# A depthwise convolution moved from shifted vector taps to a four-phase block form on TensorE

**Profiler page.** How to read it: one execution, slowest core, us unless ns; L and a number is a source line. 1 busy time by engine, 2 the same in 40 slices (tenths; PEclk the granted TensorE clock), 3 DMA queues, 4 the chain that set the end, 5 groups by cost and what they waited for, 6 DMA issues and landing times.

```text
span 2659.8 us, 36980 instructions
## 1 busy us (share of the span) xinstructions
PE 2456.7 (92%) x14763; PEld 2355.2 (89%) x14763; DVE 1350.2 (51%) x1238; ACT 524.4 (20%) x923; POOL 769.0 (29%) x400
## 2 busy tenths in 40 slices
PE   3999995799999999999989989889999999999996
PEld 3988884699999999999989967689999999999996
DVE  3688887644443344444364656644444443344444
ACT  2322222321101101110120057512111101101113
POOL 1132220422333333333323123322333333333320
PEclk9999897799999999999999979988999999999998
DMA  4200000111111111111111020011111111111111
GB/s 123 73 24 24 24 24 2 47 39 40 48 47 40 47 47 47 43 44 47 47 32 40 17 60 1 9 32 40 41 48 47 47 47 40 47 47 47 44 35 70
DMA packets 156782, 110.93 MB, mean 42 GB/s; under 512 B 6488, under 2 KB 142056, under 8 KB 156600
## 3 DMA queue, kind: packets, MB, share of 16 engines
q1 hardware_dynamic: 155504, 103.10, 14.9%
q10 hardware_dynamic: 1219, 7.01, 0.9%
HBM read 105.20 MB, written 8.10 MB: 43 GB/s over the span
## 4 chain that ended last, share of the span: by engine, by line
PE 82%; DVE 9%; issue 3%; ACT 3%; DMA 1%; ACTq 1%; DVEq 0%; POOL 0%
PE PS L1427 53%; PE PS L1445 15%; PE PS L1540 5%; DVE CONV L793 2%; PE PS L1318 2%; PE PS L1479 2%; PE PS L1349 2%; PE PS L1321 1%; DVE X L694 1%; DMA WK<-in_state_conv 1%; ACT WK L1176 1%; DVE WK L889 1%; PE PS L1596 1%; PE PS L1562 1%; DVE WK L667 1%
## 5 line engine op out<-in xcount | busy, mean ns | idle before, releaser
L1427 PE MATMUL PS<-H,W 128*128 128x344 f32 x9504 | 1531.3, 323 | 49.3 <-DVE H L869 21.9
L1427 PEld LDWEIGHTS PS<-H,W 128*128 128x128 f32 x9504 | 1517.7, 190 | 55.9 <-issue 41.2
L451 POOL CAST W<-RAW 128x1024 fp32r<-128x1024 f32 x176 | 193.2, 1097 | 1571.1 <-issue 763.7
L1445 PE MATMUL PS<-MID,W 128*128 128x344 f32 x3168 | 513.7, 323 | 20.4 <-DVE X L694 10.5
L1445 PEld LDWEIGHTS PS<-MID,W 128*128 128x128 f32 x3168 | 504.5, 190 | 26.9 <-DVE X L694 16.5
L453 POOL TENSOR_TENSOR W<-RAW,W 128x1024 fp32r<-128x1024 f32 x176 | 476.7, 2709 | 14.1
L694 DVE TENSOR_TENSOR X<-PS,X 128x1032 f32<-128x1032 f32 (+1 forms) x184 | 226.2, 1230 | 231.2 <-PE PS L1445 183.4
L793 DVE SCALAR_TENSOR_TENSOR CONV<-WK,PAR,CONV 128x1024 f32 (+1 forms) x152 | 224.2, 1475 | 18.0 <-DVE CONV L793 2.1
L913 DVE TENSOR_TENSOR WK<-PS,WK 128x1032 f32<-128x1032 f32 x44 | 54.2, 1233 | 300.0 <-PE PS L1427 297.7
L1183 ACT ACTIVATE MID<-WK 128x1032 fp32r<-128x1032 f32 x44 | 47.0, 1069 | 678.2 <-DVE WK L915 678.2
L889 DVE TENSOR_TENSOR WK<-PS,WK 128x1032 f32<-128x1032 f32 x44 | 54.3, 1233 | 223.9 <-PE PS L1427 223.8
(11 more groups left out here) (178 smaller groups left out, 1530.4 us busy)
## 6 DMA issues: line engine op xcount, KB each, us to landing
RAW<-in_ffn_w_in SPq DMA_DIRECT2D x176, 256.0 KB, 3.8
RAW<-in_ffn_w_down SPq DMA_DIRECT2D x88, 256.0 KB, 3.7
RAW<-in_conv_w_pw SPq DMA_DIRECT2D x48, 256.0 KB, 4.0
RAW<-in_attn_w_qkv SPq DMA_DIRECT2D x24, 256.0 KB, 3.8
XIN<-in_x_prompt SPq DMA_DIRECT2D x8, 512.0 KB, 11.1
RAW<-in_attn_w_o SPq DMA_DIRECT2D x32, 128.0 KB, 2.8
out_y_prompt<-YOUT SPq DMA_DIRECT2D x8, 512.0 KB
WK<-in_const_rope ACTq DMA_DIRECT2D x1, 1032.0 KB, 5.3
```

Source lines behind the costliest of these rows:

```text
L451: nc.gpsimd.tensor_copy(W[:, slot, 0, :], RAW[:, slot, :]).then_inc(s_hi, hi.up())
L1427: last = matmul(PS[:, 3 * side + c, 0:CH], W[:, slot, wp, k * P:(k + 1) * P], H[:, hp, k, c * CH:(c + 1) * CH], start=(k == 0 and q == 0), ...
L1445: last = matmul(PS[:, 3 * side + c, 0:CH], W[:, slot, wp, t * BANK + m * P:t * BANK + (m + 1) * P], MID[:, t, hp, c * CH:(c + 1) * CH], st ...
```

**Old kernel.**

- median of 3 runs: 2662.21 us (2658.35 to 2663.65)
- the profiled execution: 2661.61 us, span 2659.8 us
- PE busy: 2456.7 us (92%)
- DVE, ACT, POOL busy: 1350.2, 524.4, 769.0 us
- convolution stage, from the first `last_taps` to the end of the last gate dense: 106.76 to 397.24 us
- last taps and LayerNorm, to the steady part of w_pw2: 397.24 to 490.89 us
- the rest of w_pw2: 490.89 to 580.33 us
- FFN, attention, FFN, output: 580.33 to 2659.8 us

**Computes.**

```
a   = h @ w_pw1 + b_pw1                        # (T, 2048)
glu = a[..., :1024] * sigmoid(a[..., 1024:])   # value half, gate half
full = concatenate([hist, glu], axis=1)        # 30 rows of history, zero for the prompt
c   = silu(layernorm(causal_dwconv31(full, w_dw) + b_dw))   # 31 taps per channel
out = c @ w_pw2 + b_pw2;   x = x + out
```

**Modification.** The 31 taps go to PE altogether, in another form. A tile of 128 channels is cut into four groups of 32 (`PCH`). The prompt's columns are taken modulo 4 (`NPH` phases). For a group, the 128 partitions of `PB` hold 4 phases x 32 channels, 256 columns each, and the convolution is nine lag matrices (`NLAG`) of 128 x 128, block-diagonal in the channels, applied at nine column offsets: 4 groups x 9 lags x 3 passes = 108 matmuls of 256 columns for a tile (`convolve`). The 66 matmuls of 512 columns, the 19 DVE taps, ACT's tap 0 and the 176 small ACT diagonals of the stage go.

- GLU high and low parts are written phase by phase (a stride of four floats in `GL`) into `GS`, and 16 DMAs on SP's queue bring them into `PB` (`relay_in`).
- DVE builds the two parts of a group's lag matrices from a table and a block-diagonal of ones: eight products of 1152 columns a tile into two buffers `EB` (`expand`).
- ACT takes each group's 256 columns out of PSUM with the bias, and 16 DMAs on ACT's queue bring them to `CONV` (`take_conv`); of the last tile half go on SP's queue.
- The table `COEF` is cleared by POOL and filled by 32 ACT instructions at the start; DVE splits it (`lag_tables`).
- `EB`, `PB`, the low table and a scratch lie over `X`, so SP stores `X` to DRAM (4.2 MB) after it is made and loads it back after the last convolution.
- The gate dense comes first, then the value dense; the convolution of tile i comes after both denses of tile i+1.
- LayerNorm: tile 0's mean over its 128 channels (`M0`) is subtracted from every tile, POOL adds the tiles and their squares (ACT) as they come, PE adds the last tile's part itself, and the variance is taken as mean of squares less square of mean on 9 columns of `TOK`; the scale is broadcast like the other norms'. DVE centres and scales all tiles, POOL none.
- The first two w_pw2 tiles are computed together, k-tile by k-tile (`dense_pair`).

PE around the first tile, before: the value dense of tile 1 ends the first row, then the taps of tile 0, then the gate dense.

The diff, cut to its core:

```
+            def relay_in(i):
+                sp.wait_ge(s_gs, i + 1)
+                for g in range(NGR):
+                    if i > 0:
+                        sp.wait_ge(s_td, NGR * (i - 1) + g + 1)
+                    for r in range(NPH):
+                        dst = PB[r * PCH:(r + 1) * PCH, :, g, PAD:PAD + SPP].bitcast(F32)
+                        src = GS[g * PCH:(g + 1) * PCH, :, (NPH - 1 - r) * SPP:(NPH - r) * SPP].bitcast(F32)
+                        sp.dma_start(dst, src).then_inc(s_in[g], 16)
...
+            load(halves(w_pw1, D), 0)
+            load(halves(w_pw1, 0), 1)
...
+            sp.dma_start(XD, X[:, :, :]).then_inc(s_spill, 16)
+            load(halves(w_pw1, P + D), 0)
+            load(halves(w_pw1, P), 1)
+            for i in range(KT):
+                load(halves(w_pw1, (i + 2) * P + D) if i + 2 < KT else halves(w_pw2, (i + 2 - KT) * 2 * P), 0)
+                relay_in(i)
+                if i + 2 < KT:
+                    load(halves(w_pw1, (i + 2) * P), 1)
...
+            last_rows_out()
+            sp.wait_ge(s_td, NGR * KT)
+            sp.dma_start(X[:, :, :], XD).then_inc(s_back, 16)
...
             split(0, 32, True)
+            pool.wait_ge(s_raw[1], raw[1].next(32))
+            pool.wait_ge(s_td, NGR * (KT - 2) + 1)
+            started.n += 1
+            halve(1)
             add_conv(KT - 2)
...
+            def expand(i, g):
+                e = i * NGR + g
+                if e >= 2:
+                    dve.wait_ge(s_td, e - 1)
+                ones = BD.unsqueeze(1).broadcast_to((P, LCOL, PCH))
+                for part, lags in ((0, COEF), (1, COEFL)):
+                    last = v.tensor_tensor(EB[:, e % 2, part, :, :], ones,
+                                           lags[:, e, :].unsqueeze(2).broadcast_to((P, LCOL, PCH)), ALU.mult)
+                last.then_inc(s_eb, 1)
...
+            def take_conv(i):
+                for g in range(NGR):
+                    act.wait_ge(s_td, NGR * i + g + 1)
+                    F_(CP[:, g, :], PS[:, 6 + g % 2, (g // 2) * SPP:(g // 2 + 1) * SPP], ACT.Identity,
+                       bias=BDW4[:, NGR * i + g:NGR * i + g + 1]).then_inc(s_ev, 1)
+                    act.wait_ge(s_ev, NGR * i + g + 1)
+                    for r in range(NPH if i < KT - 1 else NPH // 2):
+                        q = NPH - 1 - r
+                        act.dma_start(conv_rows(i, g, q), CP[q * PCH:(q + 1) * PCH, g, :]).then_inc(s_out, 16)
...
+            def convolve():
+                for g in range(NGR):
+                    if ev.due(1):
+                        pe.wait_ge(s_ev, ev.at(1))
+                    ev.n += 1
+                    pe.wait_ge(s_eb, eb.next())
+                    pe.wait_ge(s_in[g], inn[g].next(16 * NPH))
+                    for j in range(NLAG):
+                        for q, (wp, gp) in enumerate(PASSES):
+                            last = matmul(PS[:, 6 + g % 2, (g // 2) * SPP:(g // 2 + 1) * SPP],
...
             dense(0, 0)
-            last_taps()
             dense(1, 1)
+            convolve()
...
+            pe.wait_ge(s_cs, 2 * (KT - 1))
+            column_sums(3, ACC, True, False)
+            column_sums(4, ACC2, True, False)
+            mean_sums(ACC, True, False)
+            pe.wait_ge(s_d, KT)
+            column_sums(3, CONV[:, KT - 1, :], False, True).then_inc(s_ln, 1)
+            mean_sums(CONV[:, KT - 1, :], False, True).then_inc(s_ln, 1)
+            pe.wait_ge(s_sqc, KT)
+            column_sums(4, SQC, False, True).then_inc(s_ln, 1)
...
+            dense_pair()
```

More of the change, by code:

```diff
@@ L27 @@
 HIST = CW - 1
-NT = 11
-NLATE = 3
-NTA = 7
+NPH = 4
+PCH = P // NPH
+TPP = T // NPH
+SPP = SEQ // NPH
+NLAG = 9
+LCOL = NPH * NLAG
+PAD = NLAG - 1
+NGR = P // PCH
 K_TILE = (6, 0)
@@ L796, in finish_tile @@
[L796 to L809 removed]
+            GL, TA, TG, SIG = (WK[:, k, 0:T] for k in (4, 2, 3, 5))
@@ L843, in _ @@
-            conv_tile(KT - 1)
-            dve.wait_ge(s_td, td.next())
-            finish_tile(KT - 1)
-            MU = TG[:, 0:T]
-            dve.wait_ge(s_sum, sums.next())
-            v.tensor_scalar(chunks(MU), side(0), 1.0 / D, None, ALU.mult).then_inc(s_v, own.up())
-            dve.wait_ge(s_v, own.at())
-            cen = Count()
-            with turns(dve, 0, KT, {cen: 1}) as i:
-                c = tile(CONV, i)
-                v.tensor_tensor(c, c, MU, ALU.subtract).then_inc(s_conv, cen.up())
@@ L1133, in _ @@
-            with turns(act, 0, KT - 1, {pr: 2, sig: 1, glu: 1, tap0: 1, gh: 1, diag: 2, td: 1}) as i:
-                conv_act(i)
-                act.wait_ge(s_td, td.next())
-                diagonals(i + 1, DIAGA, 0)
-            conv_act(KT - 1)
-            acc.n += 1
-            sums.n += 1
-            cen, sqd = Count(), Count()
-            for m in range(KT):
-                act.wait_ge(s_conv, cen.next())
-                if m >= 2:
-                    act.wait_ge(s_sqd, sqd.next())
-                F_(LNSQ[m % 2], tile(CONV, m), ACT.Square).then_inc(s_sq, sq.up())
@@ L1147, in _ @@
-            act.wait_ge(s_sqd, sqd.next(2))
-            F_(chunks(RS), PS[:, 0:3, 0:CH], ACT.Sqrt, scale=1.0 / D, bias=EPSC[:, :]).then_inc(s_root, root.up())
+            act.wait_ge(s_cz, 1)
+            for blk in range(NPH):
+                for a_ in range(NGR):
+                    to, of = slice(blk * PCH, (blk + 1) * PCH), slice(a_ * PCH, (a_ + 1) * PCH)
+                    lags = COEF[to].rearrange("p (m a) k -> p m a k", a=NGR)[:, :, a_, blk + 2:blk + 2 + CW]
+                    F_(lags, PAR[of, :, R_DW:R_DW + CW], ACT.Copy)
+                    last = F_(BDW4[to, :].rearrange("p (m a) -> p m a", a=NGR)[:, :, a_:a_ + 1],
+                              PAR[of, :, R_BDW:R_BDW + 1], ACT.Copy)
@@ L1565, in _, with column_sums, mean_sums @@
-            dense(0, 0, wait_h=True)
-            dense(1, 1)
+                convolve()
+            convolve()
+            def column_sums(bank, src, first, last):
+                for b in range(NB + 1):
+                    n = P if b < NB else NS
+                    mm_ = matmul(PS[0:n, bank, b:b + 1], src[:, b * P:b * P + n], ONES[:, 0:1], start=first and b == 0, stop=last,
+                                 skip_group_check=True)
+                return mm_
+            def mean_sums(src, first, last):
+                for c in range(NCH):
+                    mm_ = matmul(PS[:, c, 0:CH], ONES, src[:, c * CH:(c + 1) * CH], start=first, stop=last,
+                                 skip_group_check=True)
+                return mm_
```

406 lines of the change are left out of this document (246 added, 160 removed).

**Estimate beforehand.** TensorE was taken as the bound, with 82% of the chain of waits. From 2661.6 us, 63.4 less in the loop and 17.4 less in the tail gave 2581 us; within 12 us had chance 0.50, range 2566 to 2608.

**After the run.** Change in run time: -3.0%.

The changed kernel takes **2579.76 us** (median of 4 runs, 2576.99 to 2585.69), beside 2660.37 (2658.35 to 2663.65) for the kernel before on the same chip: a ratio of 0.9699, 95% interval 0.9678 to 0.972. The forecast was 2581. A second series of five runs gave 2581.14 and 0.9703 (0.9689 to 0.9718). The profiled execution has a span of 2578.6 us.

A forecast was written before the change was run, and what follows sets the result against it.

The forecast's parts named there:

- sums: Tail, after tile 7's convolution: PE's single-column sums of 3.31 us and sums by ones of 3.77, in all 20.8 us.
- pair: Tail, first two w_pw2 tiles: DVE paces the k-tiles, the eighth ready after 20.1 us, PE through after 26.4.
- The reading of the chain: Kernel before: 82% of the chain of waits is PE, 9% DVE, the latter almost wholly in the convolution stage.
- The loop: Tiles' denses and convolutions: cycle 22.9 + 12.7 = 35.6 us, last dense ending at 333.8 instead of 397.24, 63.4 us less.
- rival (b): Convolution on PE: a narrow matmul is no cheaper than the dense's, 2616 us; (a) and this in full, chance 0.10.
- (a): Loop: DVE's pairs set PE's pace, 2621 us, at half that excess 2601; milder form 0.22, in full with rival (b) 0.10.
- The relays: Loop's row DMAs: 0.27 to 0.60 us an issue, landed at 21 after the value dense, next scaling at 24.2; hidden.
- Rival (d): SP's queue holds each relay until it lands, so the kernel ends slower, 2701 us; this or another such cost, chance 0.04.
- The start: Before the first convolution: store of X, some 14 us, and table work hidden; tile 1's value dense ends at 118.2.
- The tail: From the last dense to the six denses' end: 35 + 20.8 + 13 + 26.4 + 1.9 + 68.6 = 165.7 against 183.1, 17.4 us less.
- Rival (c): Tail: no collision, 7 us less in tiles 6 and 7, sums by ones 4 less; 2570 us, chance 0.12 (below 2569).
- The stride: High part, low part, silu at a stride of four floats: priced contiguous, 1.27 and 1.25 us; double price gives 2584.

The follow-up runs named there:

- two_passes: Changed kernel without the third of the convolution's three matmul passes (weights' low part), 36 of 108 narrow matmuls a tile fewer: 2572.78 us, cycle 33.59 us.
- relays_out_on_sp: Changed kernel with each tile's 16 row transfers out issued by SP after the next tile's 16 in, not by ACT after each group: 2614.05 us.
- no_phases: Changed kernel with high part, low part and silu reading and writing columns in order instead of by phase, so other values are convolved: 2583.43 us.
- filled: Changed kernel plus 84 unused matmuls in two PE waits of the tail, 40 ahead of tile 7's third group, 44 ahead of the pair: 2579.82 us.
- both2: Changed kernel with POOL's split after tile 6's additions, last pairs before tile 6's shift, ACT's square behind tile 7's first eviction: 2570.47 us; repeat 2571.76.

**Why the prediction was right, step by step.**

| step | predicted | measured |
|---|---|---|
| first convolution starts | 118.2 | 117.63 |
| 108 narrow matmuls | 12.7 | 274.38 - 261.59 = 12.8 |
| cycle | 35.6 | 35.52 |
| convolution of tile 6 starts (end of last dense) | 333.8 | 332.62 |
| from there: tile 6's convolution ends | 16.6 | 18.3 |
| tile 7's convolution after that | 18.4 | 20.8 |
| sums | 20.8 | 14.7 |
| to the first k-tile of the pair | 13 | 13.2 |
| pair | 26.4 | 26.0 |
| wait for the split weights | 1.9 | 2.5 |
| six denses | 68.6 | 70.0 |
| the whole tail | 165.7 | 498.14 - 332.62 = 165.5 |

**The reading of the chain** that the prediction starts from was wrong, without harm to the sum. DVE's 9% does not lie "almost wholly in the convolution stage": of some 246 us on the chain of before, 27 lie ahead of 106.76, 43 between 106.76 and 397.24, 68 in the stretch up to 490.89, and 109 behind 580.33, where nothing was touched. No term of the sum rests on it.

**The loop** was right in each term. The price of a narrow matmul, taken from the attention scores, was 0.119 us for 0.118, which removes rival (b). Tile 0's mean took 1.88 us of the 2 taken; its rows by themselves give 1.7, not the 1.9 worked out from them. A pair's product cost 1.36 and 1.35 us as the low part's row said, so (a) did not come; two_passes shows how near it was. That POOL is idle during the convolution was a reading of the order, and relays_out_on_sp shows it to be the step on which the steady loop rests.

**The relays** were right in outcome and wrong in size. I took 0.27 to 0.6 us an issue; ACT took 0.61 (2.44 for four) and SP 0.64 (10.28 for 16). The data land 2.1 us after an issue, so the last one at 283.03 + 2.1 = 285.1, 23.5 us after the dense, not 21; the scaling that overwrites its source starts at 285.94. The slack was 0.8 us and not 3.2. Rival (d), a queue that holds each relay until it lands, is excluded by the same rows. What my list of costs lacked is the cost that relays_out_on_sp found: not the queue's time but what comes due behind a late row.

**The start** was hidden as said: the store of X landed after 13.0 us (14 predicted), the load back after 15.1, both far ahead of use.

**The tail** came out within 0.2 us by luck: errors cancelled, and one of the prediction's own signs of being wrong, sums far from 21 us, did come. The turns of DVE and POOL in tiles 6 and 7 happened where the prediction put them, but cost 4.1 us more: DVE's strided low part took 4.10 us beside POOL, tile 6's rows landed later (shift at 357.51, 24.9 after the last dense, not 20.6), and after a wait PE ran groups at part clock (81 matmuls in 11.39 us for 9.7, 54 in 8.35 for 6.4). The sums were priced at half clock throughout and ran at it only in part: 1.96, 3.19, 3.81, 2.3, 2.0 and 1.97 us, 6.1 less than the term; no_phases took 19.0 us for the same sums, near the price that I took. The pair is paced by DVE as predicted, and filled shows that the clock has no part in it. The six denses took 1.4 us more than their term, at a granted clock of 0.98. Rival (c), a tail without collisions, was a real 7 us and more, as both2 shows, but it had to be made.

**The stride.** The low part and ACT's high part took 1.99 and 2.07 us, the silu 2.27, for the 1.27 and 1.25 taken. The page "SBUF — State Buffer" of the Trainium skill, section "Door 1: The DMA port swizzle", says that an access that enters a new 16-byte line is penalised, and yet gives 4 fp32 as how far one can stride for free; the trace agrees with the first, with 2.07 against 1.06 us for 1024 floats on ACT, and a stride of four floats was not free here. The 2584 worked out from a double price did not come, but not because the stride was free: in the tail the first silu took 1.0 us more, tile 6's wait 0.7 and the pair 0.75, and the shorter sums covered them.

**What to carry to other kernels.**

Ask of each transfer what work comes due when it lands and beside what that work then runs: moving the row transfers to a queue with room cost 34 us, half of it because POOL's additions and split slid under DVE's products, the rest at two places that waited for the rows themselves. Waits in a tail come in layers: two of them removed singly gave nothing, together 3.5 us, and reading who released the next one (POOL, held by ACT's square) gave 6 more. Where a kernel's untouched rest scatters by 7 us, judge an edit at the first instruction behind it and not by the total.

**What was not expected of the hardware.**

- Sums over single columns can run into the slow clock with no wait ahead of it. In the changed kernel 18 matmuls of one column took 1.96 us, the next 18, with no wait between, 3.19, and six of 344 columns after them 3.81, where 2.00 is what they take at full clock. The next 18 took 2.07 to 3.53 in the ten profiles that began the sums at full clock, and in relays_out_on_sp no fall came at all, at 353 to 460 GB/s of transfers, so heavy transfers beside the sums do not by themselves bring it. In two profiles of the same kernel (both2 and both2_five) the fall came at different places, and the sums took 14.7 and 16.4 us; what sets the place is open.
- Short transfers of 32 and 64 KB occupied the issuing queue for 0.61 to 0.64 us each, whichever of the two engines issued them, and landed 1.9 to 2.1 us later.
- DVE's and POOL's two-operand work takes turns, as the prediction had it, and the price shows on both sides: a product of 1.36 us takes 3.5 while POOL's addition, 2.4 alone, takes 3.4.
